# Three of eight inverse roots in a layer's first query and key stage: from square root and reciprocal to logarithm, exponential and a Newton step

## The chip, the cores and the metric

The kernel runs as one program on one core of a Trainium2 chip. The metric is the device time of an execution in microseconds (us), the median of several runs. A profile is taken of one execution; its span goes from the first to the last instruction.

## What is computed

The reference chains two transformer blocks over 512 tokens of width 1024, in 32-bit floats: a first block with three attention branches and an MLP, and a second block of two layers. Each of the two layers is: a gated FFN, then a mixer, then a gated FFN, each behind a norm that is modulated by a condition. The mixer has three branches: an attention with relative positions over chunks, a pooling, and an attention with forgetting. The attention over chunks begins with a norm of queries and keys by head:

```python
def rms_norm_2(x, gain):
    xf = x.astype(jnp.float32)
    y = xf * lax.rsqrt(jnp.mean(xf * xf, axis=-1, keepdims=True) + EPS)
    return (y * gain.astype(jnp.float32)).astype(x.dtype)

def chunked_relpos_attention(q, k, v, gq, gk, rel_bias):
    B, S, H, dh = q.shape
    qf = rms_norm_2(q, gq).astype(jnp.float32) * (dh ** -0.5)
    kf = rms_norm_2(k, gk).astype(jnp.float32)
    ...
```

with 8 heads of 64, so 512 columns of queries and 512 of keys. The change concerns the inverse root in these two norms, in both layers.

## The kernel before

**Products.** Activations lie with features on the 128 partitions and the 512 tokens along the free dimension. A dense product of 32-bit accuracy is made of three matmuls, high by high, high by low and low by high (lines 1472 to 1474, helper `mm3`): GpSimd splits each loaded piece of weights into a high and a low part (lines 1425 and 1428). A group is one output tile of 128 features by 512 tokens, accumulated over 8 chunks in one bank of PSUM.

**Order.** `plan()` writes one list of steps, and each engine runs through this list in order and does its part of each step, with semaphores between the engines. Nothing is reordered while it runs. A group's products are issued in quanta of two chunks (six matmuls). Steps that follow a group with a delay are put on the list `LATER`; after each quantum the count of every entry goes down by one, and at most one entry, the first, is put into the order when its count is at zero.

**The stage of the change.** In `layer()`, behind the first FFN of each of the two layers, come four groups of queries, q0 to q3, and four of keys, k0 to k3, in the order q0, k0, q1, k1, q2, k2, q3, k3, and then four groups of values. The first three are woven into the norm ahead of them and take the banks 6, 7 and 5; from k1 on the groups go around the banks 0, 1 and 3. So q3 takes the bank of k1 again, and waits until k1's normed output has been written.

**A root.** Each of these groups has a root, which goes through these steps (`new_root`):

- ScalarE squares the group's bank into one of two buffers (`root_square`, line 1752).
- `qsum`: TensorE sums the squares by head, with a matrix of ones (`root_sum`, line 1566, recorded as two matmuls). All roots share one bank for that, number 4 (`SUM_BANK`). Line 1566 waits for the signal `qk_rooted` of the root before, which says that this bank is free.
- ScalarE and VectorE make the inverse root in one of two buffers, `rs_t` (`root`, `inverse`).
- `qfin`: VectorE multiplies the group's bank, its gain and the inverse root into the output (`root_out`, line 2101), which frees the group's bank.

The sum and the two halves of the inverse are three entries of `LATER`, so three quanta of products lie on TensorE between two sums.

**Two forms of the inverse root.** In the old form, ScalarE makes a square root (line 1762) and signals `qk_rooted`, and VectorE takes a reciprocal in two halves of 256 columns (line 2085). In the form with logarithms (`logs=True`), the same steps do this:

```python
fn(mean, mean, ACT.Identity, **root_of(q.what))         # ScalarE, lines 1766 to 1773
fn(r, mean, ACT.Ln)
fn(r, r, ACT.Exp, scale=-0.5)
E.wait_ge("qk_out", q.n - 1)
fn(rs_t[:, (q.n + 1) % 2, :], r, ACT.Square)
v.scalar_tensor_tensor(mean, mean, -0.5, rs_t[:, (q.n + 1) % 2, :], ALU.mult, ALU.mult)   # VectorE, line 2076
v.scalar_tensor_tensor(r, mean, 1.5, r, ALU.add, ALU.mult).then_inc(sem["qk_rooted"], 1)  # line 2080
```

`mean` is the shared bank 4. The Square goes to the buffer of the other root, so it waits until the output of the root before is there.

**Tables.** An activation function of ScalarE needs its table to be loaded. The build puts a load (ACT_TABLE_LOAD) in front of an activation whose function is not in the table that is loaded; Square, Copy and Identity never need one. One load is written by hand: the step `tables` (line 1870) loads the table that holds both logarithm and exponential, behind the stage of the change and ahead of the attention over chunks. Within that attention the queries and keys of the other attention (`qc`, `kc`) are made, eight roots in each layer, with `logs=True`. Ahead of the stage of the change, the norm takes a square root (line 1692).

Of the kernel before, what the change touches and what calls it, by code (L numbers as in the profile page):

```python
# [54 lines left out]
MIX_FIRST, MIX_RING = (6, 7, 5), (0, 1, 3)  # L55
# [29 lines left out]
def put(*step):  # L85
    ORDER.append(step)
# [85 lines left out]
def dense(kind, key, after, n=KC, src="h", ring=BARE_RING, width=P):  # L172
    return Group(kind, n, src, ring, width, lambda: [new_piece(key, n * width)], after, key=key)
# [14 lines left out]
def flush():  # L188
    while LATER:
        passed()  # L190
# [14 lines left out]
def run_all(jobs):  # L205
    for _ in stretches(jobs):
        pass
# [36 lines left out]
def new_root(what, gain, dest, src, logs=False):  # L244
    q = Root(what, gain, dest, src, tick("qk_squared"), logs)
    for name in ("qk_summed", "qk_rooted", "qk_out"):
        assert tick(name) == q.n
    if logs:
        q.squares = tick("qk_squares")
    else:  # L250
        q.inverses = tick("qk_inverse", PARTS)
    put("qsq", q)

    def total():
        q.sum_before = take(SUM_BANK)
        HELD[SUM_BANK] = ("qk_rooted", q.n)
        put("qsum", q)

    def inverse(part):
        put("qinv", q, part)  # L260
        if part < PARTS - 1:
            return
        put("qfin", q)
        ROOTED[0] = q.n
        if what == "differential":
            tick("br_hi")
            q.out = tick("br_lo")
            HELD[SUM_BANK] = READY[("br_a", dest[1])] = ("br_lo", q.out)

    late(total, 2)  # L270
    for part in range(PARTS):
        late(lambda part=part: inverse(part), 3 + part)
    return q


def normed(key, what, gain, dest, ring=BARE_RING, logs=False):
    def after(g):
        q = new_root(what, gain, dest, g, logs)
        READY[dest] = q.n
        HELD[g.bank] = ("qk_out", q.n)  # L280
    return dense("normed", key, after, ring=ring)
# [11 lines left out]
def plain(key, dest, ring, width=P):  # L293
    return dense("plain", key, lambda g: plain_out(g, dest), ring=ring, width=width)


def token_groups(key, cols, tensor, ring=BARE_RING):

    held = []

    def pieces():
        if not held:
            held.extend(new_piece(key + (k,), 2 * cols) for k in range(4))
        return held
    return [Group("token", KC, "h", ring, cols, pieces, lambda g: plain_out(g, (tensor, g.block)), b, b == TB - 1)
            for b in range(TB)]
# [38 lines left out]
def new_norm(which, sq, spread, nt, halves=BOTH):  # L345
    return Norm(which, sq, spread, nt, halves, {}, {}, {}, {})
# [71 lines left out]
def in_banks(groups, banks):  # L418
    for g, b in zip(groups, banks):
        g.ring = (b,)  # L420
    return groups


def norm_rest(m, firsts):

    if m.halves == WHOLE:
        norm_sum(m, -1)
        put("prep1")
        put("prep2")
        load_bias(0, 0)  # L430
        load_bias(1, 0)
        norm_spread(m, -1)
        for c in norm_chunks(m, -1):
            for g in firsts:
                mm(g, c, c + 1)
        return

    second = norm_chunks(m, 1)
    for c in range(KC):
        for g in firsts:  # L440
            mm(g, c, c + 1, 0)
        next(m.first, None)
        if c == 1:
            norm_sum(m, 1)
        if c == 3:
            norm_spread(m, 1)
        if c >= 4:
            next(second)
    sums = quarter_sums(m) if m.quartered else iter(())
    for c in range(KC):  # L450
        for g in firsts:
            mm(g, c, c + 1, 1)
        if next(second, None) is None:
            next(sums, None)
    for _ in sums:
        pass
# [102 lines left out]
def chain_of(kinds, layer):  # L559
    return Chain([u for kind in kinds for u in duos_of(kind, layer)], [])  # L560
# [407 lines left out]
def ffn(l, n, m, nxt):  # L968
    at = 0
    stop = ADA_PART * {(0, 0): 5, (0, 1): 7, (1, 0): 9, (1, 1): 0}[l, n]  # L970
    for part, chunks in enumerate(FFN_PARTS):
        first = 0
        if part == 0:
            groups = []
            for t in (0, 1):
                groups += up_groups(True, (("fg", l, n, at + t), ("fu", l, n, at + t)), t)
            norm_rest(m, in_banks(groups, FFN_FIRST))
            first = 4
        jobs = [g for t in range(2, first) for g in up_groups(True, (("fg", l, n, at + t), ("fu", l, n, at + t)), t)]
        for t in range(first, chunks, 2):  # L980
            kinds = [[(kind, l, n, at + t + i) for i in TWO] for kind in ("fg", "fu")]
            banks = SET_BANKS[(chunks - t) // 2 % 2 == 0]
            jobs.append(lambda kinds=kinds, t=t, banks=banks: new_set(kinds, ((t, t + 1),) * 2, banks, m))
        keys, closes = [("fd", l, n, part, d) for d in range(KC)], part == 2 and nxt
        if part == 0 and stop:
            jobs += [ada_load, ada_load]
        if not closes:
            groups = down_groups(keys, chunks, "a", (l, 2 * n), ring=DOWN_FOUR)
            jobs += with_ada(groups, stop) if stop and part < 2 else groups
        run_all(jobs)  # L990
        at += chunks
        if closes:
            close(keys, chunks, "a", (l, 2 * n), nxt)
    flush()


def pool_steps(g, ring):

    def shift(step):
        put("pshift", g, step)  # L1000

    def last():
        tick("pool_in")
        put("plast", g)

    def product():
        at = RING_AT[ring]
        RING_AT[ring] = at + 1
        b = ring[at % len(ring)]
        n = tick("pool_mm")  # L1010
        assert tick("pool_hi") == n and tick("pool_lo") == n
        put("pool", g, b, take(b), n)
        HELD[b] = READY[("br_b", g)] = ("pool_lo", n)
        late(lambda: put("plow", g, b, n))
    return [lambda s=s: shift(s) for s in range(g + 1)] + [last], product
# [9 lines left out]
def layer(l, m):  # L1025

    mix = new_norm((l, 1), *MIX_NORM)
    ffn(l, 0, m, mix)
    q = [normed((l, "qa", i), "query", (l, 0), ("r0", i), MIX_RING) for i in range(4)]
    k = [normed((l, "ka", i), "key", (l, 1), ("r0", 4 + i), MIX_RING) for i in range(4)]  # L1030
    order = [q[0], k[0], q[1], k[1], q[2], k[2], q[3], k[3]]
    norm_rest(mix, in_banks(order[:3], MIX_FIRST))
    run_all(order[3:] + token_groups((l, "va"), S, "v0", MIX_RING))
    flush()

    ring = MIX_RINGS["att_a2"]
    u = [plain((l, "u", g), ("r1", g), ring) for g in range(4)]
    f = plain((l, "f"), ("f",), ring, width=8)
    q = [normed((l, "qc", i), "query", (l, 2), ("r2", i), ring, True) for i in range(4)]
    k = [normed((l, "kc", i), "key", (l, 3), ("r2", 4 + i), ring, True) for i in range(4)]  # L1040


    steps = [pool_steps(g, ring) for g in range(4)]
    products = [product for _, product in steps]
    groups = [q[0], f, k[0], u[0], q[1], u[1], k[1], u[2], q[2], u[3], k[2],
              *token_groups((l, "vc"), S, "v1", ring), q[3], k[3]]
    jobs, chain = [], []
    for g in groups:
        jobs.append(g)
        for _ in range(2):  # L1050
            if chain and not (chain[0] in products and g.kind == "normed"):
                jobs.append(chain.pop(0))
        if g is k[0]:
            jobs.append(forget)
        if g is u[0]:
            jobs.append(lambda: put("fstore"))
        if g in u:
            shifts, product = steps[u.index(g)]
            chain += shifts + [product]
    jobs += chain  # L1060
    put("tables")
    weave(chain_of(("att_a2",), l), "att_a2", jobs)
    ring = MIX_RINGS["att_c2"]
    weave(chain_of(("att_c2",), l), "att_c2", merge((l + 1, 1), "br_b", "set", ring) + merge((l + 1, 0), "br_a", "mid", ring))
    if l == 0:
        tick("cond_loaded", 16)
        put("condload")
    run_all(merge((l + 1, 2), "br_c", "last"))
    flush()
    nxt = new_norm((l, 2), *FFN_NORM)  # L1070
    close([("wo", l + 1, d) for d in range(KC)], KC, "m", (l, 1), nxt)
    after = new_norm((1, 0), *FFN_NORM) if l == 0 else None
    ffn(l, 1, nxt, after)
    return after
# [1466 lines left out]
```

## Time and profile before

| | us |
|---|---|
| median of 3 runs | 3477.14 (3475.12 to 3487.23) |
| the profiled execution | 3475.41 |
| its span | 3473.6 |
| TensorE busy | 3358.7 (97%) |
| VectorE busy | 1747.1 (50%) |
| ScalarE busy | 1374.6 (40%) |
| GpSimd busy | 2081.0 (60%) |

Engines: PE is TensorE, DVE is VectorE, ACT is ScalarE, POOL is GpSimd. L12 is line 12 of the kernel. Busy times of matmuls overlap, as they are pipelined and their ends are modelled. "Idle before" is the time that an engine stood before an instruction, with the instruction that ended the wait behind the arrow.

### The profile page before, as it was taken

What the parts mean: (1) busy time and instruction counts of PE and PEld (TensorE: products, weight loads), DVE (VectorE), ACT (ScalarE), POOL (GpSimd) and SP (SyncE); (2) the same over time, 40 slices, a digit from 0 to 9 for tenths busy, and PEclk for the clock granted to TensorE, in tenths of its full rate; (3) what the DMA queues carried; (4) which work ended last, traced back from release to release, by engine and by line L of the source; (5) the groups of instructions that cost most, each with busy time, mean ns of one, the idle gap of its engine ahead of it and who ended that gap; (6) DMA issues with size and microseconds to landing.
All of it is one profiled execution on the core that took longest, in us unless ns stands there. A gap on an engine that the chain in (4) does not pass through costs nothing.

```text
span 3473.6 us, 51316 instructions
## 1 busy us (share of the span) xinstructions
PE 3358.7 (97%) x20178; PEld 2843.8 (82%) x20178; DVE 1747.1 (50%) x3376; ACT 1374.6 (40%) x2906; POOL 2081.0 (60%) x1242
## 2 busy tenths in 40 slices
PE   7888999999999999999999999999999999999999
PEld 6665777978889999767778999999997677789998
DVE  6554342567646675543223666566755432236444
ACT  2656552323334334254322433453342543224333
POOL 7514556656575567554668556756675546675565
PEclk9998999999999999999999999999999999999999
DMA  3212223255423543221223354325422212232232
GB/s 143 68 61 82 70 68 104 91 212 185 161 92 106 210 176 99 72 73 62 91 94 107 118 198 176 102 100 218 176 90 74 74 67 85 82 107 98 98 104 80
DMA packets 108272, 388.66 MB, mean 112 GB/s; under 512 B 12400, under 2 KB 12784, under 8 KB 98816
## 3 DMA queue, kind: packets, MB, share of 16 engines
q1 hardware_dynamic: 88272, 292.76, 25.1%
q10 hardware_dynamic: 19760, 92.62, 7.3%
q8 instruction: 161, 2.64, 0.3%
q14 instruction: 79, 0.65, 0.1%
HBM read 383.20 MB, written 2.13 MB: 111 GB/s over the span
## 4 chain that ended last, share of the span: by engine, by line
PE 83%; DVE 8%; ACT 4%; DMA 2%; POOL 1%; issue 1%; ACTq 0%; DVEq 0%; POOLq 0%
PE psum L1472 18%; PE psum L1474 17%; PE psum L1473 17%; PE psum L1541 7%; PE psum L1543 7%; PE psum L1542 7%; PE psum L1580 2%; DMA ada_t<-ada_dram 2%; PE psum L1622 2%; PE psum L1597 2%; PE psum L1566 1%; DVE rs_t L2085 1%; DVE ada_t L2217 1%; POOL w_lo L1428 1%; POOL w_hi L1425 1%
## 5 line engine op out<-in xcount | busy, mean ns | idle before, releaser
L1425 POOL TENSOR_TENSOR w_hi<-raw,ones 128x1024 fp32r<-128x1024 f32 (+2 forms) x425 | 724.6, 1705 | 679.7 <-PE psum L1474 671.9
L1428 POOL TENSOR_TENSOR w_lo<-raw,w_hi 128x1024 fp32r<-128x1024 f32 (+2 forms) x425 | 915.3, 2154 | 33.4
L1440 POOL TENSOR_TENSOR w_hi<-raw,w_hi 128x512 fp32r<-128x512 f32 x336 | 432.9, 1302 | 581.4 <-ACT w_hi L1725 576.0
L1472 PE MATMUL psum<-h_hi,w_hi 128*128 128x512 f32 (+2 forms) x1608 | 627.4, 390 | 23.8 <-DVE r L2101 9.4
L1474 PE MATMUL psum<-h_hi,w_lo 128*128 128x512 f32 (+2 forms) x1608 | 589.6, 367 | 0.0
L1473 PE MATMUL psum<-h_lo,w_hi 128*128 128x512 f32 (+2 forms) x1608 | 588.9, 366 | 0.0
L1472 PE MATMUL psum<-a_hi,w_hi 128*128 128x512 f32 (+1 forms) x1064 | 394.9, 371 | 7.3 <-DVE a_lo L2372 7.3
L1472 PEld LDWEIGHTS psum<-h_hi,w_hi 128*128 128x128 f32 (+1 forms) x1608 | 305.7, 190 | 107.3 <-issue 40.4
L1473 PE MATMUL psum<-a_lo,w_hi 128*128 128x512 f32 (+1 forms) x1064 | 393.0, 369 | 0.0
L1474 PE MATMUL psum<-a_hi,w_lo 128*128 128x512 f32 (+1 forms) x1064 | 392.8, 369 | 0.0
L1541 PE MATMUL psum<-t_hi,w_hi 128*128 128x256 f32 x1344 | 383.3, 285 | 9.5 <-DVE w_hi L2066 9.5
L1542 PE MATMUL psum<-t_lo,w_hi 128*128 128x256 f32 x1344 | 382.5, 285 | 0.0
L1543 PE MATMUL psum<-t_hi,w_hi 128*128 128x256 f32 x1344 | 382.5, 285 | 0.0
L1725 ACT ACTIVATE w_hi<-raw 128x512 fp32r<-128x512 f32 x336 | 207.1, 626 | 386.3 <-DVE mod_raw L2217 264.6
L1474 PEld LDWEIGHTS psum<-h_hi,w_lo 128*128 128x128 f32 (+1 forms) x1608 | 305.2, 190 | 52.4
L1473 PEld LDWEIGHTS psum<-h_lo,w_hi 128*128 128x128 f32 (+1 forms) x1608 | 306.1, 190 | 49.4 <-issue 8.9
L1541 PE MATMUL psum<-h_hi,w_hi 128*128 128x256 f32 x1008 | 286.9, 285 | 5.8 <-DVE x L2378 5.8
L1543 PE MATMUL psum<-h_hi,w_hi 128*128 128x256 f32 x1008 | 286.4, 284 | 0.0
L1542 PE MATMUL psum<-h_lo,w_hi 128*128 128x256 f32 x1008 | 286.4, 284 | 0.0
L1541 PEld LDWEIGHTS psum<-t_hi,w_hi 128*128 128x128 f32 x1344 | 260.1, 194 | 10.9 <-DVE w_hi L2066 10.9
L1543 PEld LDWEIGHTS psum<-t_hi,w_hi 128*128 128x128 f32 x1344 | 260.3, 194 | 0.0
L1542 PEld LDWEIGHTS psum<-t_lo,w_hi 128*128 128x128 f32 x1344 | 260.3, 194 | 0.0
(233 smaller groups left out, 6297.7 us busy)
## 6 DMA issues: line engine op xcount, KB each, us to landing
raw<-weights_dram SPq DMA_DIRECT2D x487, 512.0 KB, 3.5
ada_t<-ada_dram ACTq DMA_DIRECT2D x72, 1024.0 KB, 6.2
raw<-weights_dram SPq DMA_DIRECT2D x76, 256.0 KB, 2.6
raw<-weights_dram SPq DMA_DIRECT2D x32, 384.0 KB, 3.7
bias_t<-biases_dram ACTq DMA_DIRECT2D x36, 256.0 KB, 3.0
bias_t<-cum_dram ACTq DMA_DIRECT2D x16, 256.0 KB, 3.9
out_dram<-x SPq DMA_DIRECT2D x8, 256.0 KB, 2.0
raw<-weights_dram SPq DMA_DIRECT2D x4, 408.0 KB, 3.1
```

The costliest lines, as they stand in the source:

```text
L1425: nc.gpsimd.tensor_tensor(high, piece, ones[:, 0:1].to_broadcast([P, n]), ALU.mult)\
L1428: nc.gpsimd.tensor_tensor(w_lo[:, p % NR, 0:n], piece, high.bitcast(F32), ALU.subtract)\
L1440: nc.gpsimd.tensor_tensor(low_of(op), src, high_of(op).bitcast(F32), ALU.subtract)\
L1472: mm(dst, lh, rh, start=first, stop=False)
L1473: mm(dst, lh, rl, start=False, stop=False)
L1474: return mm(dst, ll, rh, start=False, stop=last)
L1541: mm(dst, wh[:, w], hi, start=start, stop=False, skip_group_check=True)
L1542: mm(dst, wh[:, w], lo, start=False, stop=False, skip_group_check=True)
L1543: ins = mm(dst, wl[:, w], hi, start=False, stop=stop, skip_group_check=True)
L1580: ins = mm(bank(SCORE_BANKS[half], w), q, k, start=True, stop=u.kind != "att_c2")
L1597: ins = nc.tensor.transpose(psum[:, o + b * P:o + (b + 1) * P], s[:, b * P:(b + 1) * P], ident)
L1725: fn(high_of(op), src, ACT.Copy).then_inc(sem["high_act"], 1)
```

## The change

In each of the two layers the roots of q0, q1 and k0 get `logs=True`, the other five keep the square root and the reciprocal. `normed` has this argument last, and hands it to `new_root`; both forms are in the kernel before.

```diff
     mix = new_norm((l, 1), *MIX_NORM)
     ffn(l, 0, m, mix)
-    q = [normed((l, "qa", i), "query", (l, 0), ("r0", i), MIX_RING) for i in range(4)]
-    k = [normed((l, "ka", i), "key", (l, 1), ("r0", 4 + i), MIX_RING) for i in range(4)]
+    q = [normed((l, "qa", i), "query", (l, 0), ("r0", i), MIX_RING, i < 2) for i in range(4)]
+    k = [normed((l, "ka", i), "key", (l, 1), ("r0", 4 + i), MIX_RING, i < 1) for i in range(4)]
     order = [q[0], k[0], q[1], k[1], q[2], k[2], q[3], k[3]]
     norm_rest(mix, in_banks(order[:3], MIX_FIRST))
```

## Rows read from the trace of the kernel before

**Rows 1.** The page: busy us by engine, and the chain that ended last, by engine.
```profile
PE 3358.7 (97%) x20178; PEld 2843.8 (82%) x20178; DVE 1747.1 (50%) x3376; ACT 1374.6 (40%) x2906; POOL 2081.0 (60%) x1242
...
PE 83%; DVE 8%; ACT 4%; DMA 2%; POOL 1%; issue 1%; ACTq 0%; DVEq 0%; POOLq 0%
```

**Rows 2.** Timeline, PE, q3's first product in both layers: start, us [idle before <-releaser].
```profile
1431.31 0.79 PE L1472 MATMUL psum<-h_hi,w_hi 128*128 128x512 f32 x1 [3.57 <-DVE r L2101]
...
2650.64 0.80 PE L1472 MATMUL psum<-h_hi,w_hi 128*128 128x512 f32 x1 [3.57 <-DVE r L2101]
```

**Rows 3.** Windows, PE: from:to, us, busy (instructions), granted clock, DMA share, GB/s.
```profile
1427.50:1431.30 3.80, 0.24 (x2) 0.95 0.04 9
1431.30:1434.70 3.40, 3.39 (x9) 0.55 0.00 0
```

**Rows 4.** Chain in order of time, sums of q0, k0, k1; q2's of layer 1.
```profile
1410.55 0.86 PE psum L1566 x2
...
1415.53 0.86 PE psum L1566 x2
...
1425.49 0.88 PE psum L1566 x2
...
2653.57 1.71 PE psum L1566 x2
```

**Rows 5.** Timeline, ACT, behind q0's sum.
```profile
1411.44 0.60 ACT L1752 ACTIVATE sq_t<-psum 128x512 f32<-128x512 f32 x1 [3.24 <-PE psum L1566]
1411.94 0.69 ACT L1762 ACTIVATE rs_t<-psum,eps_t 128x512 f32<-128x512 f32 x1
```

**Rows 6.** Timeline, DVE, inverse and output of q0, inverse of k1.
```profile
1412.66 3.36 DVE L2085 RECIPROCAL rs_t<-rs_t 128x256 f32<-128x256 f32 x2 [10.03 <-ACT rs_t L1762]
1416.06 0.75 DVE L2101 SCALAR_TENSOR_TENSOR r<-psum,lay,rs_t 128x512 f32<-128x512 f32 x1
...
1427.11 3.36 DVE L2085 RECIPROCAL rs_t<-rs_t 128x256 f32<-128x256 f32 x2 [0.34 <-ACT rs_t L1762]
```

**Rows 7.** Timeline, ACT, the first root with logarithms (qc 0, layer 0).
```profile
1479.33 0.66 ACT L1766 ACTIVATE psum<-psum,eps_t 128x512 f32<-128x512 f32 x1 [1.36 <-PE psum L1566]
1480.02 0.60 ACT L1768 ACTIVATE rs_t<-psum 128x512 f32<-128x512 f32 x1
1480.65 0.63 ACT L1770 ACTIVATE rs_t<-rs_t 128x512 f32<-128x512 f32 x1
1481.31 0.63 ACT L1773 ACTIVATE rs_t<-rs_t 128x512 f32<-128x512 f32 x1
```

**Rows 8.** Timeline, DVE, the two products of the same root.
```profile
1481.97 0.70 DVE L2076 SCALAR_TENSOR_TENSOR psum<-psum,rs_t 128x512 f32<-128x512 f32 x1 [5.48 <-ACT rs_t L1773]
...
1483.40 0.69 DVE L2080 SCALAR_TENSOR_TENSOR rs_t<-psum,rs_t 128x512 f32<-128x512 f32 x1
```

**Rows 9.** Timeline, ACT, loads of tables; line 1903 by its source view.
```profile
206.99 1.28 ACT L1762 ACT_TABLE_LOAD   x1
210.50 0.69 ACT L1762 ACTIVATE rs_t<-psum,eps_t 128x512 f32<-128x512 f32 x1 [2.23 <-PE psum L1566]
211.21 1.28 ACT L1792 ACT_TABLE_LOAD   x1
212.50 0.72 ACT L1792 ACTIVATE s_sb<-s_sb,row_min 128x512 f32<-128x512 f32 x1
...
L1903 ACT ACTIVATE gates<-v_bc x1: 279/279/279, 234.1 to 234.1; 128x96 f32<-128x96 f32 x1
...
1627.42 1.28 ACT L1938 ACT_TABLE_LOAD   x1
...
1629.44 0.71 ACT L1792 ACTIVATE s_sb<-s_sb,row_min 128x512 f32<-128x512 f32 x1
```

**Rows 10.** Timeline, PE, two of its eight waits of over 2.7 us.
```profile
757.92 0.36 PE L1541 MATMUL psum<-h_hi,w_hi 128*128 128x256 f32 x1 [2.71 <-DVE x L2378]
...
2762.21 1.22 PE L1682 MATMUL psum<-pool_d,lay 128*128 128x512 f32 x1 [4.23 <-DVE pool_d L2262]
```

## The prediction

> **What bounds the kernel now.** I read the page's first and fourth parts, then the busy time by stretch around the two places that the change touches, then the timelines of TensorE (PE), ScalarE (ACT) and VectorE (DVE) there. PE is busy for 97% of the span and holds 83% of the chain that ended last [rows 1], so a change counts where it lets PE stand. The eight roots of a layer lie at 1407 to 1455 us (layer 0) and 2626 to 2675 us (layer 1). There PE stands once in each layer: 3.57 us before q3's first product, released by DVE's line 2101, that is by k1's finished output, whose bank q3 takes [rows 2]. While PE stands and behind it the granted clock falls: 0.55 over the 3.4 us from 1431.3, the lower of its two levels (1.2 against 2.4 GHz) for nearly all of it [rows 3]. Up to there PE goes from group to group without a gap, and puts in the sums of the roots of q0, k0, q1 and k1 one after the other: they start at 1410.55, 1415.53 and so on to 1425.49, 4.98 us apart, 0.86 us each [rows 4]. From the end of one sum to the place of the next PE has 4.98 - 0.86 = 4.12 us of products.
>
> In the old form ACT takes the sum 0.53 us after its end (1411.41 to 1411.94; one Square comes first) for a Sqrt of 0.69 us [rows 5]. With that Sqrt the sum's bank is free, 1.2 us after the sum, and the next sum, which takes the same bank, never waits for it. The two reciprocals (3.36 us) and the product with the gain (0.75 us) follow on DVE [rows 6] and delay no sum.
>
> **The change part by part.** Roots q0, k0 and q1 of both layers go to the log form: six roots. The reader should see that the bank is now held longer: line 2080 on DVE, not ACT's Sqrt, signals it free, because DVE keeps -0.5 times the mean in it for the Newton step.
>
> *The chain of one log root.* The kernel has sixteen such roots later on. In the first, Identity starts at 1479.33, then Ln 1480.02, Exp 1480.65 and Square 1481.31 [rows 7], and DVE's first product at 1481.97, that is 2.64 us from Identity to DVE. The two products take 0.70 and 0.69 us [rows 8], with some 0.05 us between them (my estimate from the gaps of 0.03 us on ACT): 1.44 us. With the 0.53 us ahead of it, the bank is free 0.53 + 2.64 + 1.44 = 4.61 us after the sum. The next sum's place is at 4.12, so it is late by 0.5 us even if no table is loaded.
>
> *The tables.* Those sixteen roots run behind a load written by hand (step "tables"). The three new ones run ahead of it, behind the Sqrt of the norm. So the build has to put loads among them. What a load costs: 211.21 to 212.50, 1.29 us from its start to the next activation's start [rows 9]. How many there are is the main unknown. The Exp behind the load at 211.21 and the Tanh of line 1903 at 234.1 share a table, as no load lies between them; the hand-loaded table has Ln and Exp but no Tanh, as a Tanh behind it needs a load at 1627.42, and the Exp at 1629.44 then needs none [rows 9]. So two tables hold Exp, and a load made for Exp alone takes the one that goes with Tanh. I take it that the build serves Ln in the same way, for itself alone, with a table that holds Ln without Exp, and that Ln and Exp then evict each other: two loads in each new root. The bounds are one load in a layer (Ln gets the shared table) and two a root; I take the upper, since the one function that can be read here is served without regard to the other.
>
> A rule of the Trainium skill stands against this row: "ScalarE: Activation LUTs", section What ACT_TABLE_LOAD costs, gives 1283 ns for the load and 1380 ns for a drain, 2.66 us for a switch. The load's 1283 ns agree with the trace; a drain is not to be seen at 211.21 [rows 9]. By the page the twelve loads on the path would add 12 x 1.37 = 16.4 us more to the sum below.
>
> *The sum.* With two loads the bank is free 4.61 + 2 x 1.29 = 7.19 us after its sum, so the next sum waits 7.19 - 4.12 = 3.07 us, and everything on PE behind it. Three roots hold three sums (those of k0, q1, k1): 9.2 us a layer, 18.4 us in both.
>
> *The clock.* PE stands 3.07 us each time. Eight waits of PE in the trace are of 2.71 to 4.23 us (the shortest and one of the two longest stand in [rows 10]); each has a stretch of lower clock beginning before its end or within 2 us of it. The work that follows here is the sum, which took 1.71 us at the lower level against 0.86 [rows 4], then 4.12 us of products which may take up to 3.07 us more before the next sum is later than its bank. So of a lower clock only the 0.85 us of the sum is on the path, and a slowed stretch makes the next wait shorter, which may spare the next fall. Bounds 0 and 6 x 0.85 = 5.1 us; I take half, 2.6 us.
>
> *What costs nothing.* Going back to Sqrt for k1 is a load too, but a load doesn't wait for its activation's input: at 206.99 one runs while ACT waits for the sum until 210.50 [rows 9]. For k1 the time from the end of q1's Square to the end of k1's sum is 1.44 + 0.86 = 2.3 us, over 1.29; without that cover it costs 1.3 us a layer. DVE loses 3.36 - 1.39 = 1.97 us of work a root, 11.8 us in all, and gains nothing by it: its reciprocal for k1 waited 0.34 us for ACT, not for DVE's own earlier roots [rows 6]. So PE's wait before q3 stays at 3.57 us, since k1 keeps the old form. The new wait of ACT (Square overwrites the other buffer, after the former root's output) isn't late: that output is there 0.75 us after the bank is free, before the next sum ends. Behind ACT's longer root stand only the Squares of later groups, which wait for the sums anyway. Splitting of weights on GpSimd and their loads gain time while PE stands.
>
> In all 18.4 + 2.6 = 21 us. The profiled execution took 3475.4 us (span 3473.6), which gives 3496.4; the median of the runs shown is 1.7 us above it, which gives 3498.1. I say 3497.
>
> **The rivals.**
>
> One load a layer. If Ln gets the table that holds Exp as well, q0's chain has one load and k0's and q1's none: waits of 0.5 + 1.3, 0.5 and 0.5 us, 2.8 us a layer, 5.6 us in all, waits too short for a fall of the clock: about 3482. For it: such a table is in the kernel [rows 7 and 9]. Against it: the load for Exp does not pick it. The Trainium skill, "ScalarE: Activation LUTs", section Table sets, counts Ln followed by Exp as one load, as one set has both; no row here shows a load made for Ln.
>
> Slower still. The falls of the clock are not hidden, or the way back to Sqrt is not: six waits with 3.4 us at half speed each lose 1.7 us, 10 us, and the load 2.6 us: 18.4 + 12.8 = 31 us, 3507.
>
> No change. The sums are not held, because the bank's release isn't what PE meets at that place; then nothing on PE's path moves: 3477. Against it: line 1566 waits for that signal, and 4.61 us is over 4.12 without any load.
>
> Faster. DVE's queue sets k1's output, and the 1.97 us that each of three roots frees brings it forward, so that the wait before q3 goes: 3.57 us and 1.7 us of lower clock a layer, 10.5 us in all: 3467. This would decide if DVE were still at work on q1 when k1's Sqrt ends; the row says that it had waited 0.34 us for that Sqrt [rows 6].
>
> **How the numbers follow.** The forecast holds 0.72 of the chance, one load a layer 0.14, slower still 0.07, no change 0.04, faster 0.03. The forecast's own range goes from 16 to 27 us (below: nothing for the clock, and 0.4 us less a root; above: all 5.1 us of the clock, and 0.6 us more a root): 3492 to 3503. The range with one load a layer below and most of slower still above is 3481 to 3507. Half a per cent, about what a measurement of this kernel can tell, is 17.4 us. Of the forecast's cases 6 in 7 lie above it, with slower still 0.69 in all. Within 0.5% lie the rest of the forecast, one load, no change and the faster rival's 10.5 us: 0.29. Faster by over 0.5% needs more than both waits before q3 are worth: 0.02.
>
> **What would show it.** In the profile after: twelve loads at lines 1768 and 1770 (six each), and two more at 1762; loads at 1768 alone, one a layer, would show the first rival. Identity to Square of the new roots some 5.2 us. PE stands before line 1566 three times a layer for about 3 us (less where the clock is low), released by DVE's line 2080, and the wait before q3 is still 3.6 us. The sums of q0 to k1 lie some 8 us apart instead of 4.98. DVE's reciprocals of 256 columns fall from 78 to 66. The prediction is wrong if PE doesn't wait at 1566, or if the wait before q3 shrinks.

## The result, and the profile after

The changed kernel takes 3498.1 us (median of 8 runs) against 3475.3 of the kernel before on the same chips: ratio 1.0069, 95% interval 1.0055 to 1.0082, so 19 to 28 us slower. The profiled execution has a span of 3492.6 us. The forecast was 3497.

The page's busy times and the shares of the chain, as in [rows 1]:

```profile
PE 3357.5 (96%) x20178; PEld 2839.5 (81%) x20178; DVE 1734.5 (50%) x3376; ACT 1403.2 (40%) x2938; POOL 2081.2 (60%) x1242
...
PE 80%; DVE 8%; ACT 5%; DMA 3%; issue 2%; POOL 1%; ACTq 0%; DVEq 0%; POOLq 0%
```

VectorE has 12.6 us less to do and ScalarE 28.6 us more; TensorE (PE) has the same work, and a smaller share of the chain. The groups by line on ScalarE and VectorE say where this comes from (instructions | busy us, mean ns | idle before):

```profile
L1762 ACT ACT_TABLE_LOAD x18 | 23.1, 1283 | 2.0 <-issue 1.7
L1768 ACT ACT_TABLE_LOAD x6 | 7.7, 1283 | 0.1
L1770 ACT ACT_TABLE_LOAD x6 | 7.7, 1283 | 0.1
```
```profile
L2085 DVE RECIPROCAL rs_t<-rs_t 128x256 f32<-128x256 f32 x66 | 111.9, 1728 | 45.3 <-ACT rs_t L1762 45.3
```

Twelve loads stand inside the six new roots, one ahead of Ln and one ahead of Exp, and two more on the way back to Sqrt (18 at line 1762 instead of 16). The timeline of ScalarE for q0 in layer 0 (start, us, [idle before <-releaser]) answers to [rows 5 and 7]:

```profile
1409.28 0.66 ACT L1766 ACTIVATE psum<-psum,eps_t 128x512 f32<-128x512 f32 x1
1409.95 1.28 ACT L1768 ACT_TABLE_LOAD   x1
1411.24 0.60 ACT L1768 ACTIVATE rs_t<-psum 128x512 f32<-128x512 f32 x1
1411.86 1.28 ACT L1770 ACT_TABLE_LOAD   x1
1413.16 0.63 ACT L1770 ACTIVATE rs_t<-rs_t 128x512 f32<-128x512 f32 x1
1413.82 0.63 ACT L1773 ACTIVATE rs_t<-rs_t 128x512 f32<-128x512 f32 x1
...
1432.78 1.28 ACT L1762 ACT_TABLE_LOAD   x1
1435.50 0.69 ACT L1762 ACTIVATE rs_t<-psum,eps_t 128x512 f32<-128x512 f32 x1 [1.44 <-PE psum L1566]
```

From Identity to VectorE's first product at 1414.48 it is 5.20 us, 2.64 in [rows 7 and 8]. The load for the way back to Sqrt runs at 1432.78 while ScalarE waits for k1's sum until 1435.50, and costs nothing. TensorE now stands ahead of the sums, as its timeline shows; the last two rows are k1's sum in layer 0 and, in layer 1, q3's first product:

```profile
1416.05 1.19 PE L1566 MATMUL psum<-sq_t,cst 128*128 128x512 f32 x1 [3.20 <-DVE rs_t L2080]
...
1425.40 0.80 PE L1566 MATMUL psum<-sq_t,cst 128*128 128x512 f32 x1 [2.72 <-DVE rs_t L2080]
...
1434.36 0.67 PE L1566 MATMUL psum<-sq_t,cst 128*128 128x512 f32 x1 [2.10 <-DVE rs_t L2080]
...
2670.89 0.50 PE L1472 MATMUL psum<-h_hi,w_hi 128*128 128x512 f32 x1 [2.45 <-DVE r L2101]
```

The releaser is the one to look at: line 2080 is VectorE's second product, the step that now signals bank 4 free. The sums in the chain of waits, against 4.98 us apart and 0.86 us each in [rows 4]:

```profile
1407.88 0.87 PE psum L1566 x2
...
1416.05 2.06 PE psum L1566 x2
...
1425.40 1.67 PE psum L1566 x2
...
1434.36 1.11 PE psum L1566 x2
```

From the end of a sum to the start of the next it is 1416.05 - 1408.75 = 7.30 us, then 7.29 and 7.29; before it was 4.12. These 7.3 us are now the hold of the bank: the time from the end of a sum until the next may have it. The windows of TensorE (from:to, us, busy, granted clock) around the first and the third wait:

```profile
1412.90:1416.05 3.15, 0.00 (x0) 0.92 0.40 143
1416.05:1419.20 3.15, 3.15 (x6) 0.53 0.00 0
...
1434.36:1436.80 2.44, 2.44 (x8) 1.00 0.02 7
```

Behind the first wait the clock is at its lower level, and the sum takes 2.06 us; behind the third it is full, and the sum still takes 1.11 us.

**The account.** From the start of q0's sum to q3's first product it was 20.8 us in both layers; it is 1440.42 - 1407.88 = 32.5 and 31.9 now: 22.9 us more. Six times 7.30 - 4.12 is 19.1 us, and the six delayed sums take 2.06, 1.67, 1.11, 1.47, 1.11 and 1.58 instead of 0.86 us each, 3.8 us. Together 22.9 us, so nothing of the loss in this stage is left over. The two profiled spans differ by 19.0 us, as the rest of the execution came out 4 us shorter in this one; the interval of the runs holds both.

### The profile page after: what moved, and what is told of

It reads as the page before. It is cut to its first block, busy times and chain, and to the rows that moved or that the text cites. A ratio compares the mean times of both kernels' runs of the same rounds, so it can differ in the third digit from the quotient of the medians.

```text
span 3492.6 us, 51352 instructions
## 1 busy us (share of the span) xinstructions
PE 3357.5 (96%) x20178; PEld 2839.5 (81%) x20178; DVE 1734.5 (50%) x3376; ACT 1403.2 (40%) x2938; POOL 2081.2 (60%) x1242
## 3 DMA queue, kind: packets, MB, share of 16 engines
q8 instruction: 161, 2.64, 0.3%
## 4 chain that ended last, share of the span: by engine, by line
PE 80%; DVE 8%; ACT 5%; DMA 3%; issue 2%; POOL 1%; ACTq 0%; DVEq 0%; POOLq 0%
PE psum L1472 17%; PE psum L1474 16%; PE psum L1473 16%; PE psum L1541 7%; PE psum L1543 7%; PE psum L1542 7%; DMA ada_t<-ada_dram 3%; PE psum L1580 2%; PE psum L1622 2%; PE psum L1597 2%; DVE ada_t L2217 1%; PE psum L1566 1%; DVE rs_t L2085 1%; POOL w_lo L1428 1%; POOL w_hi L1425 1%
```

## The experiments

"Stage" is from the start of q0's sum to the start of q3's first product, here by the first record of the sum in the timeline, which is 0.15 us more than by the chain of waits, from which the expectations count. Ratios are to the kernel before.

| run | stage, layers 0 and 1, us | wait before q3, us | ratio, 95% interval |
|---|---|---|---|
| before | 20.9, 20.9 | 3.57, 3.57 | 1 |
| changed | 32.7, 32.0 | 3.58, 2.45 | 1.0069 (1.0055 to 1.0082) |
| early table | 23.6, 23.5 | 3.58, 3.57 | 1.0018 (1.0006 to 1.0030) |
| old form with two loads | 23.6, 23.6 | 5.68, 5.68 | 1.0021 (1.0008 to 1.0035) |
| old form with four loads | 31.3, 32.0 | 4.26, 4.60 | 1.0065 (1.0043 to 1.0088) |
| mean in SBUF | 27.9, 27.9 | 10.51, 10.50 | 1.0049 (1.0032 to 1.0066) |
| mean in SBUF, early table | 23.4, 23.4 | 6.03, 6.04 | 1.0014 (1.0003 to 1.0025) |
| TensorE kept busy | 31.2, 31.2 | 3.57, 3.57 | 1.0059 (1.0044 to 1.0073) |
| six banks, ring counting on | (see there) | 0, 0 | 0.9997 (0.9988 to 1.0006) |
| six banks, ring set back | (see there) | 0, 0 | 0.9964 (0.9951 to 0.9977) |
| mean in bank 2, early table | 20.9, 20.9 | 3.57, 3.57 | 1.0005 (0.9990 to 1.0020) |
| the last two together | (see there) | 0, 0 | 0.9960 (0.9946 to 0.9974) |

**1. Early table.** The changed kernel with the table loaded once by hand, behind the norm's last square root:

```diff
         for g in firsts:
             mm(g, c, c + 1, 1)
+        if c == 5 and m.which in ((0, 1), (1, 1)):
+            put("tables")
```

> The changed kernel, with one more load by hand of the table for both logarithm and exponential, behind the norm's last square root and ahead of q0's Square. Stage = from the start of q0's sum to the start of q3's first product; before 20.8 us in both layers, with the change 32.5 and 31.9. My theory (the shared bank is held by the log chain, and two loads in it make most of its length): no load at lines 1768 and 1770 any more, the bank is free 4.6 to 4.7 us after its sum instead of 7.3, the three sums wait some 0.55 us each and no lower clock follows; with 0.25 us to refill an idle TensorE each that is 2.4 us a layer: stage 23.2 us, +5 us in all over the kernel before, ratio to it 1.001 to 1.002. Rival (the log form is dear by itself: four passes of ScalarE and two of VectorE in the place of one and two, the loads hide): stage stays at 32, +22 us.

The timeline of TensorE, k0's sum in layer 0 (lines are 2 higher here):

```profile
1422.79 0.67 PE L1568 MATMUL psum<-sq_t,cst 128*128 128x512 f32 x1 [0.64 <-DVE rs_t L2082]
```

All six waits are 0.63 to 0.65 us, the granted clock is 1.00 from 1417 to 1440 us, and the stage is 23.5 us, as the theory has it. The load by hand runs at 1408.76, while ScalarE waits until 1413.74. The loads inside the roots, with the longer waits and the lower clock that follow from them, are three quarters of the loss in the stage; what is left, 2.6 us a layer, is the log chain without loads, which is still longer than the 4.12 us between two sums.

**2. The same loads in the old form.** The kernel before, with the table switched to and fro in the roots of q0, k0 and q1:

```diff
                 if not q.logs:
+                    if q.dest in (("r0", 0), ("r0", 1), ("r0", 4)) and q.gain[0] != "small":
+                        act.preload_act_table_set("natural_log_exp_and_others")
                     fn(r, mean, ACT.Sqrt, **root_of(q.what)).then_inc(sem["qk_rooted"], 1)
```

> The kernel before, all roots with square root and reciprocal, but in each of the roots of q0, k0 and q1 of both layers the table for logarithm and exponential is loaded ahead of the Sqrt, and the table of the Sqrt again: the same twelve loads as the log roots have, without their products. My theory: the bank is free 0.53 + 2 x 1.29 + 0.69 = 3.8 us after its sum, ahead of the next sum's place at 4.12, so nothing waits: stage 20.8 us, +0 us (ratio 1.000). Rival (a load costs its own time wherever it stands, and 14 x 1.28 = 18 us is the whole loss of the change): 12 x 1.28 = 15 us slower, stage 28.5 us.

Neither number came: the stage is 23.6 us, not 20.8 and not 28.5. The timelines of ScalarE, VectorE and TensorE (lines of the first two up to 2 higher):

```profile
1412.57 1.28 ACT L1763 ACT_TABLE_LOAD   x1
1413.86 1.28 ACT L1764 ACT_TABLE_LOAD   x1
1415.15 0.69 ACT L1764 ACTIVATE rs_t<-psum,eps_t 128x512 f32<-128x512 f32 x1
...
1426.21 3.37 DVE L2087 RECIPROCAL rs_t<-rs_t 128x256 f32<-128x256 f32 x2 [1.01 <-ACT rs_t L1764]
1429.61 0.75 DVE L2103 SCALAR_TENSOR_TENSOR r<-psum,lay,rs_t 128x512 f32<-128x512 f32 x1
1430.28 3.35 DVE L2087 RECIPROCAL rs_t<-rs_t 128x256 f32<-128x256 f32 x2
...
1434.47 0.80 PE L1472 MATMUL psum<-h_hi,w_hi 128*128 128x512 f32 x1 [5.68 <-DVE r L2103]
```

At the sums the theory nearly holds: they come 5.1 to 5.2 us apart, 0.1 to 0.2 over 4.98. But q1's reciprocal begins 2.7 us later against the end of its sum, and k1's, which begins at 1430.28 with no wait for ScalarE, has to stand behind it; the wait before q3 grows by 2.1 us. The expectation had left that out. So twelve loads of 1.28 us, 15 us in all, cost 5.3 us in the two stages (7 us by the runs, whose interval of 3 to 12 us holds it): not by their own length, but by what stands behind them.

**3. Four loads a root** (log table, exp table, log table, Sqrt's table; the same place).

> The same with four loads in each of the six roots (log table, exp table, log table, and the Sqrt's again). My theory: the bank is free 0.53 + 4 x 1.29 + 0.69 = 6.4 us after its sum, the next sum waits 2.3 us, and takes some 0.4 us longer behind the wait; three times 2.7 = 8.2 us; VectorE's reciprocal of q1, which begins later, then holds back that of k1 by 2.6 us as well: stage 31.6 us, +21 us in all. Rival (a load costs its own time): 24 x 1.28 = 31 us, stage 36.

k0's sum in layer 0, by the timeline of TensorE (L1766 is the Sqrt):

```profile
1411.41 1.10 PE L1566 MATMUL psum<-sq_t,cst 128*128 128x512 f32 x2 [2.54 <-ACT rs_t L1766]
```

The stage is 31.3 and 32.0 us against 31.6, and the ratio 1.0065 is 15 to 31 us over the kernel before; this time the delay of VectorE was in the sum. From the end of a sum to the next it is 6.6 us. The three holds and the longer sums behind them are 9.2 and 9.0 us of the loss of 10.4 and 11.1; the other 1.2 and 2.1 us come behind k1's sum, where its reciprocal stands behind q1's. Most of a loss as large as the changed kernel's can so be had in the old form, by a longer hold alone.

**4. Mean in SBUF, loads as in the change.** Identity writes the mean to a tile and signals the bank free; the Square goes to a tile of its own.

```diff
-                fn(mean, mean, ACT.Identity, **root_of(q.what)).then_inc(sem["act_chain"], 1)
-                E.settle()
+                if q.dest[0] == "r0":
+                    kept_mean = mean_t[:, q.n % 2, :]
+                    fn(kept_mean, mean, ACT.Identity, **root_of(q.what)).then_inc(sem["qk_rooted"], 1)
+                    E.wait_ge("qk_rooted", q.n)
...
+                if q.dest[0] == "r0":
+                    scratch = sqr_t[:, q.n % 2, :]
...
```

> The changed kernel with its loads, but Identity writes the mean of the three log roots to SBUF and signals the bank free itself; the Square goes to a tile of its own. My theory (it is the hold of the bank that costs): no sum waits (bank free 1.2 us after its sum). ScalarE needs 5.7 us a root where sums are 4.98 apart, so it falls behind: k1's Sqrt begins some 3.2 us later against its sum and q3's wait grows from 3.6 to 7 us: stage 24 to 25.5 us, +7 to +10 us in all. Rival (ScalarE's longer chain costs by itself, whatever the bank): stage 32, +22 us.

No sum waits any more (4.98 us apart), as expected. The wait before q3 is 10.5 us and not 7. The timelines of ScalarE (k1's Sqrt), VectorE and, behind it, GpSimd and TensorE show why (lines 2 to 18 higher: L2091 and L2095 are the two products, L2103 the reciprocal):

```profile
1428.85 0.69 ACT L1764 ACTIVATE rs_t<-psum,eps_t 128x512 f32<-128x512 f32 x1
...
1421.95 0.69 DVE L2091 SCALAR_TENSOR_TENSOR mean_t<-mean_t,sqr_t 128x512 f32<-128x512 f32 x1 [1.01 <-ACT sqr_t L1785]
1422.67 2.77 DVE L2095 SCALAR_TENSOR_TENSOR rs_t<-mean_t,rs_t 128x512 f32<-128x512 f32 x1
...
1427.56 2.60 DVE L2091 SCALAR_TENSOR_TENSOR mean_t<-mean_t,sqr_t 128x512 f32<-128x512 f32 x1 [1.33 <-ACT sqr_t L1785]
1430.20 2.26 DVE L2095 SCALAR_TENSOR_TENSOR rs_t<-mean_t,rs_t 128x512 f32<-128x512 f32 x1
1432.50 0.75 DVE L2119 SCALAR_TENSOR_TENSOR r<-psum,lay,rs_t 128x512 f32<-128x512 f32 x1
1433.17 3.35 DVE L2103 RECIPROCAL rs_t<-rs_t 128x256 f32<-128x256 f32 x2
...
1419.56 2.34 POOL L1427 TENSOR_TENSOR w_hi<-raw,ones 128x1024 fp32r<-128x1024 f32 x1
1421.98 2.91 POOL L1430 TENSOR_TENSOR w_lo<-raw,w_hi 128x1024 fp32r<-128x1024 f32 x1
...
1437.36 0.80 PE L1474 MATMUL psum<-h_hi,w_hi 128*128 128x512 f32 x1 [10.51 <-DVE r L2119]
```

ScalarE falls behind as expected: k1's Sqrt begins 3.4 us after its sum, which ended at 1425.45. The rest is VectorE. With both operands in SBUF the products take up to 2.8 us, where they took 0.70 and 0.69 with one in PSUM [rows 8]. The one that took 0.69 us began at 1421.95, just behind the end of one of GpSimd's instructions (1421.90) and ahead of the next (1421.98), and that one took 2.91 us, where others of its line take 2.4. GpSimd loses too: its instruction at 1419.56 took 2.34 us, where its line takes 1.90 with VectorE's products out of the way. The Trainium skill, "SBUF — State Buffer", section Who interferes with whom, has a rule for it: VectorE and GpSimd share a pair of ports, which is "an exclusive lock", and an instruction of VectorE with two SBUF inputs contends for it with one of GpSimd that reads SBUF. The rows agree. As an estimate from these rows, with products of 0.7 us q1's output would have ended at 1427.56 + 0.70 + 0.69 + 0.75 = 1429.7 instead of 1433.2, and the wait before q3 would be the expected 7 us: two loads a root would then cost 3.5 us a layer without any hold, by ScalarE's delay. No run has the loads, fast products and no hold together.

**5. Both edits.**

> Both edits together: the mean in SBUF, the bank freed by Identity, and the table for logarithm and exponential loaded once ahead of q0's Square. My theory: no sum waits, ScalarE needs 3.1 us a root, the way back to Sqrt is hidden; k1 and q3's wait are as before the change: stage (start of q0's sum to start of q3's first product) 20.8 us, ratio to the kernel before 0.999 to 1.001. So six roots fewer on VectorE (12 us of its time) would bring nothing. Rival (VectorE's freed time brings k1's output forward): stage under 19 us, 4 us or more faster.

No sum waits, but the stage is 23.4 us and the wait before q3 6.0: the expectation is missed by the same slow products, which it had left out (timeline of VectorE; L2093 and L2097 are the products, L2105 the reciprocal):

```profile
1421.05 1.97 DVE L2093 SCALAR_TENSOR_TENSOR mean_t<-mean_t,sqr_t 128x512 f32<-128x512 f32 x1
1423.06 2.27 DVE L2097 SCALAR_TENSOR_TENSOR rs_t<-mean_t,rs_t 128x512 f32<-128x512 f32 x1
1425.36 0.75 DVE L2121 SCALAR_TENSOR_TENSOR r<-psum,lay,rs_t 128x512 f32<-128x512 f32 x1
1426.02 3.36 DVE L2105 RECIPROCAL rs_t<-rs_t 128x256 f32<-128x256 f32 x2
```

k1's Sqrt had ended at 1423.5; its reciprocal waited until 1426.0 for q1's products. 2.5 us there, 2.5 us more before q3.

**6. TensorE kept busy in the waits.** The changed kernel with twelve products, whose result nothing reads, ahead of each of the three sums:

```diff
...
+                if q.dest in (("r0", 1), ("r0", 4), ("r0", 5)) and q.gain[0] != "small":
+                    E.wait_ge("n_scaled", q.dummy)
+                    for _ in range(12):
+                        mm(bank(2), h_hi[:, 0, 0:P], h_hi[:, 0, :], start=True, stop=True)
                 E.wait_ge("qk_squared", q.n)
```

> The changed kernel, with twelve products whose result nothing reads, into a bank that is free in this stage, ahead of each of the three sums that wait (2.8 us of work in a wait of some 3.1). My theory (behind a wait the sum is dear, by the lower clock and by the refill of an idle TensorE: the six sums took 8.99 us where six unhindered ones take 5.2, so 3.8 us of the loss): sums of 0.9 us again, no lower clock but the one behind q3's wait: stage 30.3 us in both layers (32.5 and 31.9 with the change), 3.5 us less in all than the changed kernel. Rival (the clock is no part of the loss): stage 32 us.

Windows of TensorE from q0's sum to q3's wait, in both layers:

```profile
1405.00:1436.00 31.00, 26.99 (x109) 1.00 0.20 70
2634.00:2665.20 31.20, 26.94 (x109) 1.00 0.20 71
```

The lower clock is gone up to q3's wait. The stage is 31.2 us, 1.5 and 0.8 less than in the changed kernel, and from the start of q0's sum to the copy of the last value group it is 2.6 and 1.0 us less, 3.6 us together. The stage was expected at 30.3: a wait of 0.48 us was left ahead of each sum, and behind it a sum still takes some 0.25 us longer than in a run of products. By the runs alone (1.0059 against 1.0069) the two kernels can't be told apart; the clock's part rests on the traces.

**7. Six banks.** The kernel before, with k1 and what follows it on six banks:

```diff
+SIX_RING = (0, 1, 3, 6, 7, 5)
...
-    q = [normed((l, "qa", i), "query", (l, 0), ("r0", i), MIX_RING) for i in range(4)]
+    q = [normed((l, "qa", i), "query", (l, 0), ("r0", i), SIX_RING) for i in range(4)]
...
```

> The kernel before with k1 and all groups behind it on six banks (0, 1, 3, 6, 7, 5) instead of three, so that q3 takes q0's bank, which has long been free, and not k1's. My theory (TensorE stands before q3 only for the bank of k1): the wait of 3.57 us and the lower clock behind it go in both layers, 3.57 + 1.7 and 3.57 + 2.8 us: 11.6 us faster, ratio 0.9967. Rival (the roots' pace is VectorE's, the wait comes up again at a later group or at the first scores): within 3 us of the kernel before.

Layer 0 did what was expected: no wait, and 53.6 us from q0's sum to the copy of the last value group, 59.1 before. Layer 1 lost 8.6 us: nine groups had moved the ring's counter to its fourth bank, so that k1 began on q0's bank (timeline of TensorE, lines 1 higher):

```profile
2621.05 0.80 PE L1473 MATMUL psum<-h_hi,w_hi 128*128 128x512 f32 x1 [5.45 <-DVE r L2102]
```

**8. Six banks, ring set back** at the start of each layer (`RING_AT.pop(SIX_RING, None)`).

> The run with six banks again, with the ring set back to its first bank at the start of each layer. In the former run the ring went on counting, so that layer 1 began on bank 6, and k1 waited for q0's output (5.45 us) and the next but one for another (2.23 us). My theory (the wait before q3 and the lower clock behind it are 5.3 to 6.4 us a layer, and they come from the bank alone): from the start of q0's sum to the copy of the last value group 53.6 us in both layers (59.1 and 60.2 before), 12 us faster, ratio 0.9965. Rival (the wait comes up again in another place): ratio over 0.999.

The windows of TensorE over the stage, from q0's sum to the copy of the last value group:

```profile
1409.00:1462.60 53.60, 53.60 (x223) 1.00 0.21 68
2624.70:2678.30 53.60, 53.60 (x223) 1.00 0.21 67
```

and in the kernel before:

```profile
1410.40:1469.50 59.10, 55.53 (x223) 0.97 0.19 64
2629.70:2689.90 60.20, 56.63 (x223) 0.94 0.20 63
```

TensorE is busy throughout at the full clock, 5.5 and 6.6 us less: 12.1 us by the traces, 12 us by the ratio 0.9964. This is the better kernel: the old form, all eight roots of it, on other banks.

**9. Mean in bank 2, early table.** As run 5, but Identity writes to bank 2 of PSUM, which the norm has left.

> As the run with the mean in SBUF and the early table, but the mean of the three log roots goes to bank 2 of PSUM, which is free in this stage, so that VectorE's two products read one operand from PSUM and one from SBUF, as in the changed kernel. My theory (hold of the shared bank and loads are the whole price of the change; with operands in SBUF alone VectorE's products took 1.7 to 2.8 us instead of 0.7 beside GpSimd and delayed k1): the products take 0.7 us again, no sum waits, the wait before q3 is 3.57 us: stage 20.8 us, ratio 0.999 to 1.001. Rival (three roots off VectorE's reciprocals bring k1's output forward): wait before q3 under 2 us.

Timeline of VectorE, q1 and k1 in layer 0 (L2092 and L2096 are the products, L2104 the reciprocal):

```profile
1432.57 0.70 DVE L2092 SCALAR_TENSOR_TENSOR psum<-psum,sqr_t 128x512 f32<-128x512 f32 x1 [2.77 <-ACT sqr_t L1786]
1433.30 0.69 DVE L2096 SCALAR_TENSOR_TENSOR rs_t<-psum,rs_t 128x512 f32<-128x512 f32 x1
1434.03 0.75 DVE L2120 SCALAR_TENSOR_TENSOR r<-psum,lay,rs_t 128x512 f32<-128x512 f32 x1
1435.12 3.36 DVE L2104 RECIPROCAL rs_t<-rs_t 128x256 f32<-128x256 f32 x2 [0.34 <-ACT rs_t L1765]
```

All as expected: products of 0.7 us, sums 4.98 us apart, k1's reciprocal 0.34 us behind, as before the change [rows 6], and a ratio of 1.0005 that holds 1. The six log roots are then free, and 12 us less on VectorE bring nothing that the trace shows, or that the runs, with an interval of 5 us to either side, can tell.

**10. Runs 8 and 9 together.**

> The six banks and the log roots with bank 2 and the early table together. My theory: with no wait before q3 VectorE isn't on the path either, so the log form adds nothing to the six banks: as the run with six banks, ratio 0.9965 (0.995 to 0.998). Rival (VectorE's freed 12 us become worth something once the bank no longer decides): 3 us or more below the run with six banks alone.

0.9960 against 0.9964, and from q0's sum to the copy of the last value group it is 53.6 us in both. The ratios alone, with intervals of 5 us to either side, would not tell the rival's 3 us; the equal stretches do. Without the wait before q3, VectorE's time is worth nothing in this stage either.

## Why the forecast held, and where its steps did not

**The number** came out closer than its parts. The forecast counted 21 us on a start of some 3476 us; measured are 22.8 us on 3475.3. The two errors, 1.8 and 0.7 us, have opposite signs, so it is in part luck that 3497 stands only 1.1 us from 3498.1; the interval of the runs is nearly 5 us to either side.

**The hold of the bank** was the mechanism. The step put the bank free 7.19 us after its sum; it was 7.30. What the step left out is the way from VectorE to TensorE: line 2080 ended at 1415.90, and the sum began 0.15 us later. Run 9 takes the hold and the loads away with the products kept, and the loss is gone; run 1 takes the loads alone away, and what its shorter hold costs, 2.6 us a layer, is left; run 3 makes a hold without the log products, and most of the loss is there.

**Two loads a root**, the main unknown, was decided as the prediction chose it: six at line 1768 and six at line 1770. Run 1 has one load a layer, hidden, and with it the time of the first rival (3482 forecast, with a load on the path; 1.0018 is 3481.5). A load costs its 1.28 us, and the next activation follows at once (1409.95 to 1411.24). The drain of 1380 ns that the Trainium skill has beside it ("ScalarE: Activation LUTs", section What ACT_TABLE_LOAD costs) doesn't show in these rows.

**The clock's term was too small**: 2.6 us taken, 3.8 us measured, and one bound behind it was wrong. It took 1.71 us as the most that a sum can need; the first delayed sum needed 2.06, and the two that began at the full clock still needed 1.11, not 0.86. The prediction priced the clock alone. It left out that a sum behind a wait takes longer at the full clock too: 0.25 us in runs 1 and 6, 1.5 us for the six here, and the lower clock has the other 2.3. By the records most of the 0.25 us is lost overlap: in the stream q0's sum starts at 1410.38, 0.17 us ahead of the end of the product before it, and behind a wait nothing lies ahead; why the record is then 0.08 us longer as well stays open. That a slowed stretch shortens the next wait, as the prediction said, is seen in waits of 3.20, 2.72 and 2.10 us in layer 0. With the longer sums, the sums there lie 8.2 to 9.4 us apart, where the prediction had some 8.

**The wait before q3** was said to stay at 3.57 us. In layer 0 it did (3.58). In layer 1 it was 2.45, as the products ahead of it ran at the lower clock; the time to q3's first product is k1's chain either way, so nothing came of it in the sum.

**VectorE's freed time is worth nothing** in this stage: shown by the traces of runs 9 and 10. The rival that would have made the kernel faster by it is out. But the prediction's reason, 0.34 us of waiting ahead of k1's reciprocal [rows 6], is a thin one: runs 2, 4 and 5 show that a delay of q1 on VectorE by more than that goes into the wait before q3 at once, and run 2's expectation had missed it.

## What to carry to other kernels

Before a step is moved from one engine to others, see which instruction signals its input buffer free, and compare the time of hold with the time between two uses: up to that spacing the hold costs next to nothing, beyond it everything, once for each use. A chain that keeps within the spacing is not free by that alone: in run 2 the sums were hardly late, and the delay still cost 2.1 us a layer in VectorE's queue behind it. A mix of functions in one stage needs a look at where tables get loaded: here one load by hand in each layer, in a place where ScalarE waits anyway, is worth some 18 us. And the gain in this stage lay not in the form of the root but in the bank that a later group takes over: three more banks in the ring, set back for each layer, give 12 us.

## What the runs showed of the hardware

- A VectorE instruction on two SBUF operands of 128x512 took 0.69 to 2.8 us beside GpSimd's splitting of weights, against 0.70 when one operand is in PSUM (runs 4, 5 and 9). The mean's place in PSUM is what keeps these products fast; that this place is the shared bank makes the hold so long. Run 9 parts the two with another bank.
- After a wait of 0.5 to 2.1 us, two matmuls of a sum took 0.25 us longer than in a run of products, at the full clock (1.11 against 0.86 us; changed kernel, runs 1 and 6).
